# Masked attention of the second block: the value products of two heads issued in turn into the halves of one PSUM bank

## Chip, cores and metric

One Trainium2 chip, one core. The metric is the device time of one execution in microseconds (us), median of the timed runs. Its engines are PE (matrix products into PSUM), DVE (vector), ACT (scalar activations), POOL and SP (which issues the transfers). Each works through a queue of its own in a fixed order and waits on semaphores.

## What is computed

The model has two parts: a first block of two layers, and a second block of two hybrid layers on 256 tokens of width 1024. The change lies in the second block, in two of its three branches: A (block-wise causal attention) and B (attention to the best-scored positions). With 256 tokens each comes to softmax attention under a mask, 8 heads of 64, and its result is multiplied with an activated gate:

```python
    def one_block(qi):
        ...
        s_own = jnp.einsum('bhqd,bhkd->bhqk', qb, k_own) * scale
        m_own = jnp.broadcast_to(kpos_own[None, :] <= qpos[:, None], s_own.shape)
        ...
            p = masked_softmax(s_own, m_own).astype(v.dtype)
            o = jnp.einsum('bhqk,bhkd->bhqd', p, v_own)
...
    ya = moba_attention(qa, ka, va).reshape(b, s, BRANCH_WIDTH) * jax.nn.silu(a_g)
```

The third branch (four heads of 128 that attend to a memory) has no mask. The three results go through one projection each, are mixed and projected out.

## The kernel before, in words

Activations lie transposed: 128 channels on the partitions, 256 tokens along the free dimension. A linear product (`linear`) makes 128 output channels from eight tiles of 128 input channels. Weights and inputs are split into a high and a low half of fewer bits, and each of the eight tiles takes three matmuls (L1894, L1895, L1897), 24 in all. The weights arrive in a ring by DMA; ACT makes the high half of a piece of 128 x 512 (`split_hi`, L2229), DVE (L2475) or POOL (L2950) the low half. There is room for four such pieces (`NSPL = 4`), and ACT may write a fifth only when PE has used the first.

The order of the work is made by generators. `order()` yields steps, and each engine's program takes from a step what is its own, so every queue holds the same order. The attention of a branch is a generator too (`attend`), cut into pieces by `CUT`; the main line calls `pump()` after each linear product, which lets the attention go one piece further. I call a linear product with the piece behind it a slot. In the second block the main line works on the projections of branch B and on the 24 products of the mix (made in pairs by `gated_pair`, activations at L2427) while the attention of A and then that of B runs in its slots.

For a masked head a piece holds, in this order:

- `values`: three matmuls (L2171, L2172, L2173) of the values of the head (128 keys x 64 columns) with the turned probabilities, into 64 partitions of a bank of its own. Even heads take partitions 0 to 63, odd heads 64 to 127. The first matmul makes tokens 0 to 127, the second and third together tokens 128 to 255. These matmuls are in full fp32, and each appears as two passes in the trace;
- `probs_turn`: three transposes on PE (L2157) and a copy to SBUF on ACT (L2422);
- `scores` for two heads at once (L2146), every second slot. DVE adds the mask (L2836) and takes the largest value; ACT computes the exponents (L2415) in the next piece, and DVE divides by their sums (L2855, L2858).

With two heads to a score step, turns start two heads behind, and a head's values follow its turn by one slot: slot n holds values of head n-4, turn of head n-3. A branch takes twelve slots, n = 0 to 11. The two buffers for turned probabilities (`PT`) come free with the value products.

Behind the values stands the `sink` of the branch (in `branch_heads`): `gate_out` (L2911) multiplies 64 partitions of the bank with the gate, on DVE. After the next linear product `dual` splits the result into a high half (L2233, ACT) and a low half (L2480, DVE), which the branch's projection takes as inputs.

## Time and profile before

| | us |
|---|---|
| median of 3 timed runs | 2724.88 (2722.1 to 2724.93) |
| span of the profiled execution | 2720.2 |
| PE busy | 2591.6 (95%) |
| DVE busy | 1696.9 (62%) |
| ACT busy | 1218.9 (45%) |
| POOL busy | 666.8 (25%) |

The span is the profiled execution from its first to its last recorded instruction; the timed runs hold 4.7 us more around it. Shares of the span are means over stages that differ. For the attention one reads the stretches in which it runs: in layer 0 from 2208 us (first scores of A) to 2308 us (last values of B), in layer 1 from 2548 to 2649 us. A matmul's duration holds its way through the array, so the starts of two neighbours tell more than the duration of one.

### The profile page before, as it was taken

How to read it: one execution, taken by the hardware profiler on the slowest of the kernel's cores; microseconds unless marked ns; L12 is line 12 of the kernel's file. 1: busy time of each engine (PE TensorE's matmuls, PEld its weight loads, DVE VectorE, ACT ScalarE, POOL GpSimd, SP SyncE). 2: the span in 40 equal slices, each digit the busy share in tenths (PEclk: the TensorE clock that was granted, in tenths of full speed). 3: DMA queues.
4: the chain of work that ended last, by engine and by line, in shares of the span. 5: the costliest groups of instructions: out<-in, count | busy, mean ns of one | idle time of the engine just before them, and what ended most of it. 6: DMA issues, size and time to landing. Idle time of an engine off the chain costs nothing.

```text
span 2720.2 us, 43299 instructions
## 1 busy us (share of the span) xinstructions
PE 2591.6 (95%) x16792; PEld 2237.8 (82%) x16792; DVE 1696.9 (62%) x3011; ACT 1218.9 (45%) x2304; POOL 666.8 (25%) x604
## 2 busy tenths in 40 slices
PE   8999999997879999999999999999989999999998
PEld 5778887786777888787888887789988888989888
DVE  5776455898877666355654445665663567746666
ACT  4223323752153423323433224656545568555674
POOL 1011022003203111012111112121125543655335
PEclk9999999998889999999999999999999999999999
DMA  6554442220003453442443542335544443544434
GB/s 258 171 181 137 159 151 70 70 86 10 3 1 103 154 171 131 143 142 87 151 160 107 182 136 70 110 117 179 185 149 139 140 148 125 167 144 141 147 125 140
DMA packets 115868, 352.78 MB, mean 130 GB/s; under 512 B 12752, under 2 KB 14928, under 8 KB 115280
## 3 DMA queue, kind: packets, MB, share of 16 engines
q1 hardware_dynamic: 115664, 350.01, 38.2%
q8 instruction: 134, 2.20, 0.3%
q14 instruction: 70, 0.57, 0.1%
HBM read 348.91 MB, written 1.05 MB: 129 GB/s over the span
## 4 chain that ended last, share of the span: by engine, by line
PE 79%; DVE 7%; ACT 5%; DMA 3%; issue 2%; POOL 2%; SPq 1%; DVEq 0%; ACTq 0%; POOLq 0%
PE ps L1894 22%; PE ps L1897 21%; PE ps L1895 21%; DMA ring<-w_stream 2%; ACT spl L2229 1%; PE ps L1959 1%; PE ps L1936 1%; DVE big L2692 1%; DVE spl L2475 1%; PE ps L2146 1%; PE ps L1968 1%; PE ps L1906 1%; PE ps L1908 1%; PE ps L1907 1%; ACT big L2415 1%
## 5 line engine op out<-in xcount | busy, mean ns | idle before, releaser
L1894 PE MATMUL ps<-bigr,spl 128*128 128x256 f32 (+1 forms) x3880 | 1324.6, 341 | 35.9 <-DVE spl L2475 14.4
L1897 PE MATMUL ps<-bigr,spl 128*128 128x256 f32 (+1 forms) x3880 | 1303.4, 336 | 5.3 <-POOL bigr L2955 5.0
L1895 PE MATMUL ps<-bigr,spl 128*128 128x256 f32 (+1 forms) x3880 | 1301.0, 335 | 0.0
L2475 DVE TENSOR_TENSOR spl<-ring,spl 128x512 fp32r<-128x512 f32 x840 | 662.7, 795 | 665.2 <-ACT spl L2229 661.5
L2229 ACT ACTIVATE spl<-ring 128x512 fp32r<-128x512 f32 x1024 | 633.6, 627 | 811.5 <-PE ps L1897 619.6
L1894 PEld LDWEIGHTS ps<-bigr,spl 128*128 128x128 f32 x3880 | 740.2, 191 | 132.7 <-issue 28.8
L1897 PEld LDWEIGHTS ps<-bigr,spl 128*128 128x128 f32 x3880 | 739.9, 191 | 87.7 <-POOL bigr L2955 11.8
L1895 PEld LDWEIGHTS ps<-bigr,spl 128*128 128x128 f32 x3880 | 741.1, 191 | 73.9 <-issue 1.7
L2955 POOL TENSOR_TENSOR bigr<-work,bigr 128x512 fp32r<-128x512 f32 (+1 forms) x200 | 209.8, 1053 | 963.1 <-ACT bigr L2233 963.1
L2950 POOL TENSOR_TENSOR spl<-ring,spl 128x512 fp32r<-128x512 f32 x184 | 250.0, 1360 | 286.0 <-ACT spl L2229 285.3
L2233 ACT ACTIVATE bigr<-work 128x512 fp32r<-128x512 f32 (+2 forms) x240 | 123.4, 517 | 272.3 <-DVE work L2560 168.2
L2500 DVE SCALAR_TENSOR_TENSOR work<-big,small,work 128x512 f32<-128x512 f32 x175 | 125.9, 754 | 0.4
L2500 DVE SCALAR_TENSOR_TENSOR arow<-big,small,arow 128x512 f32<-128x512 f32 x161 | 115.1, 749 | 0.6
L2959 POOL TENSOR_TENSOR work<-work,X 128x512 f32<-128x512 f32 (+1 forms) x36 | 41.3, 1148 | 231.8 <-DVE X L2554 231.8
L2692 DVE SCALAR_TENSOR_TENSOR big<-big,prm 128x512 f32<-128x512 f32 x120 | 95.2, 834 | 0.0
L2560 DVE TENSOR_TENSOR work<-work,ps 128x512 f32<-128x512 f32 (+1 forms) x88 | 54.5, 619 | 54.4 <-PE ps L1897 41.4
L2253 ACT ACTIVATE work<-X 128x256 f32<-128x256 f32 (+1 forms) x80 | 39.3, 497 | 95.6 <-DVE X L2554 84.0
L2959 POOL TENSOR_TENSOR work<-work 128x512 f32<-128x512 f32 (+1 forms) x50 | 64.4, 1288 | 54.7 <-ACT work L2253 54.7
L1906 PE MATMUL ps<-spl,bigr 128*128 128x512 f32 (+1 forms) x128 | 51.7, 404 | 1.6 <-DVE spl L2475 1.0
L1968 PEld LDWEIGHTS ps<-cst,work 128*128 128x128 f32 x240 | 32.9, 202 | 24.5 <-POOL work L2959 7.0
L2554 DVE SCALAR_TENSOR_TENSOR X<-ps,small,X 128x256 f32<-128x256 f32 x80 | 35.5, 479 | 21.7 <-PE ps L1897 21.3
L2867 DVE TENSOR_TENSOR big<-big,work 128x256 f32<-128x256 f32 x52 | 30.8, 592 | 28.7 <-POOL big L3007 28.2
(309 smaller groups left out, 2432.3 us busy)
## 6 DMA issues: line engine op xcount, KB each, us to landing
ring<-w_stream SPq DMA_DIRECT2D x512, 512.0 KB, 3.4
big<-w_stream SPq DMA_DIRECT2D x256, 256.0 KB, 3.3
big<-w_stream SPq DMA_DIRECT2D x16, 512.0 KB, 11.6
X<-x_t SPq DMA_DIRECT2D x2, 1024.0 KB, 14.0
cst<-consts SPq DMA_DIRECT2D x1, 1537.5 KB, 7.1
X<-mem_t SPq DMA_DIRECT2D x1, 1024.0 KB, 5.7
out_t<-X SPq DMA_DIRECT2D x8, 128.0 KB, 2.2
prm<-params SPq DMA_DIRECT2D x1, 252.5 KB, 2.9
```

What stands on the lines that cost most here:

```text
L1894: pe.matmul(out, hi, x[0], start=k == 0, stop=False)
L1895: pe.matmul(out, lo, x[0], start=False, stop=False)
L1897: finish(pe.matmul(out, hi, x[1], start=False, stop=k == nk - 1), tile, key if k == nk - 1 else None)
L1906: pe.matmul(outs[i], src[0][:, a:b], hi, start=k == 0, stop=False)
L2229: act.activation(hi_half(h), raw_half(h), ACTF.Copy).then_inc(*sig("hi", h))
L2233: act.activation(hi, raw, ACTF.Copy).then_inc(*sig("dhi", u))
L2475: dve.tensor_tensor(lo_half(h), raw_half(h), hi_half(h), SUB).then_inc(*sig("lo", h, by="lo_dve"))
L2500: ins = dve.scalar_tensor_tensor(acc[s], slot, c, acc[s], MUL, ADD)
L2692: ins = dve.scalar_tensor_tensor(two(CF[m]), YP[m][:, :, j:j + 256], a, two(CF[m]), MUL, ADD)
L2950: pool.tensor_tensor(lo_half(h), raw_half(h), hi_half(h), SUB).then_inc(*sig("lo", h, by="lo_pool"))
L2955: pool.tensor_tensor(lo, raw, hi, SUB).then_inc(*sig("dlo", u, by="dlo_pool"))
L2959: ins = pool.tensor_copy(dst, src) if copy else pool.tensor_tensor(dst, dst, src, ADD)
```

## The change

Value products of masked heads are no longer issued one head at a time. When two heads have been turned, `values_two` takes one bank for both. It waits for both heads' copies, then issues each of the three matmuls for the first and for the second head in turn, so that neighbours in the queue write different halves of the partitions. One `sink` follows: one gate product over all 128 partitions, one split. The even head's value products move one slot back, to those of the odd head. Number and order of slots stay, and so do turns, scores and exponents. `values` keeps only the case without a mask.

```diff
+                def values_two(first, second):
+                    pair = [(it, u, pt) for it, (u, pt, _) in (first, second)]
+                    b, free, bi = banks.get()
+                    u = new()
+                    yield "values_two", u, pair, b, free
+                    for _, (_, _, pti) in (first, second):
+                        PT.give(pti, ("av", u))
+                    t = yield from first[0]["sink"](b[:, 0:L], ("av", u))
+                    banks.give(bi, t)
...
-                    if c:
+                    if len(c) > 1 and c[0][0]["mask"]:
+                        yield from values_two(c.pop(0), c.pop(0))
+                    elif c and not c[0][0]["mask"]:
                         yield from values(*c.pop(0))
...
-                            def sink(o, t, h=h, m=m, rows_=rows_):
+                            def sink(o, t, m=m):
                                 w, free, i = tmps.get()
                                 u = new()
-                                yield "gate_out", u, w[rows_, 0:L], o, G[m][rows_, :], [t, tG[m]] + free
+                                yield "gate_out", u, w[:, 0:L], o, G[m], [t, tG[m]] + free
 
                                 def parts():
-                                    x = yield from dual(w[rows_, 0:L], Y[m][0][rows_, :], Y[m][1][rows_, :], [("gate_out", u)] + fl + f_mn, "dve")
+                                    x = yield from dual(w[:, 0:L], *Y[m], [("gate_out", u)] + fl + f_mn, "dve")
...
-                    v = it["v"]
-                    pe.matmul(o[:, 0:128], v[0], pt[:, 0:128], start=True, stop=True)
-                    pe.matmul(o[:, 128:256], v[0], pt[:, 128:256], start=True, stop=False)
-                    ins = pe.matmul(o[:, 128:256], v[1], pt[:, 256:384], start=False, stop=True)
...
+            def values_two(u, pair, b, free):
+                w.all(free, done)
+                for it, turned, _ in pair:
+                    w.wait_ge(*done("ptc", turned))
+                    w.all(it["vneed"], done)
+                for k, at, q0 in ((0, 0, 0), (0, 128, 128), (1, 256, 128)):
+                    for it, _, pt in pair:
+                        ins = pe.matmul(b[it["rows"], q0:q0 + 128], it["v"][k], pt[:, at:at + 128], start=k == 0, stop=at != 128)
                 ins.then_inc(*sig("av", u))
```

Line numbers after the change are 12 to 16 higher: L1894, L1895 and L1897 become L1906, L1907 and L1909, and L2146, L2157 and the values L2158, L2169 and L2189.

PE, branch A of layer 0, from the end of the linear product ahead of slot 4 (values of head 0, turn of head 1, scores of heads 4 and 5), before:

```order
L1895 MATMUL ps<-bigr,spl 128x256
L1897 MATMUL ps<-bigr,spl 128x256
L2171 MATMUL ps<-big 64x128
L2172 MATMUL ps<-big 64x128
L2173 MATMUL ps<-big 64x128
L2157 MATMUL ps<-cst,big 128x128 x3
L2146 MATMUL ps<-big 128x128 x2
L2146 MATMUL ps<-big 128x256 x2
L1894 MATMUL ps<-bigr,spl 128x256
```

The same place after the change:

```order
L1907 MATMUL ps<-bigr,spl 128x256
L1909 MATMUL ps<-bigr,spl 128x256
L2169 MATMUL ps<-cst,big 128x128 x3
L2158 MATMUL ps<-big 128x128 x2
L2158 MATMUL ps<-big 128x256 x2
L1906 MATMUL ps<-bigr,spl 128x256
```

And the slot behind it, slot 5 (values of heads 0 and 1, turn of head 2), after the change:

```order
L1909 MATMUL ps<-bigr,spl 128x256
L2189 MATMUL ps<-big 64x128 x6
L2169 MATMUL ps<-cst,big 128x128 x3
L1906 MATMUL ps<-bigr,spl 128x256
```

Slot 4 has lost its value products, and slot 5 holds six of them in place of three.

ACT, branch A of layer 0, from the copy of head 2 (L2422) to the activations of the next pair of mix products, before (the copies of the turned probabilities are L2422, high halves of weights L2229, splits of gated results L2233):

```order
L2422 ACTIVATE big<-ps 128x384
L2229 ACTIVATE spl<-ring 128x512 x2
L2233 ACTIVATE bigr<-work 64x256
L2422 ACTIVATE big<-ps 128x384
L2229 ACTIVATE spl<-ring 128x512 x2
L2233 ACTIVATE bigr<-work 64x256
L2427 ACT_TABLE_LOAD
```

After:

```order
L2438 ACTIVATE big<-ps 128x384
L2245 ACTIVATE spl<-ring 128x512 x2
L2249 ACTIVATE bigr<-work 128x256
L2438 ACTIVATE big<-ps 128x384
L2245 ACTIVATE spl<-ring 128x512 x2
L2443 ACT_TABLE_LOAD
```

One of two splits is gone from ACT's queue, and the other is 128 partitions high. All else keeps its place.

## Rows read from the trace of the kernel before

**Rows 1.** The page's first part: engine, busy us, share of span, instructions.

```profile
span 2720.2 us, 43299 instructions
PE 2591.6 (95%) x16792; PEld 2237.8 (82%) x16792; DVE 1696.9 (62%) x3011; ACT 1218.9 (45%) x2304; POOL 666.8 (25%) x604
```

**Rows 2.** Waits of PE over the span: total us, times, longest us.

```profile
PE ps L1894 <- DVE spl L2475: 14.4, 15, 2.2
...
PE ps L2171 <- ACT big L2422: 6.2, 9, 0.9
```

**Rows 3.** Windows, two heads each; layer 0 A (third: its end), B; layer 1.

```profile
core 0: us, PE busy (x) PEld busy (x) DVE busy (x) ACT busy (x) POOL busy (x), PEclk, DMA share, GB/s
...
2224.06:2234.49 10.43, 9.64 (x74) 8.25 (x75) 6.86 (x19) 8.45 (x20) 2.55 (x2) 1.00 0.35 119
2234.49:2244.94 10.45, 9.66 (x74) 8.27 (x75) 7.80 (x22) 8.98 (x21) 2.89 (x2) 1.00 0.32 102
2244.94:2257.33 12.39, 12.39 (x99) 11.47 (x99) 8.98 (x14) 9.65 (x19) 5.12 (x4) 1.00 0.37 128
...
2278.23:2287.53 9.30, 9.30 (x74) 8.19 (x74) 7.65 (x22) 9.17 (x21) 2.54 (x2) 1.00 0.43 145
2287.53:2296.99 9.46, 9.41 (x76) 8.23 (x75) 8.66 (x21) 8.88 (x21) 2.89 (x2) 1.00 0.33 108
...
2564.27:2574.79 10.52, 9.65 (x75) 8.27 (x75) 6.56 (x20) 8.46 (x20) 2.57 (x2) 1.00 0.32 100
2574.79:2585.29 10.50, 9.64 (x74) 8.25 (x75) 7.48 (x21) 8.97 (x21) 2.58 (x2) 1.00 0.29 102
...
2618.95:2628.25 9.30, 9.30 (x74) 8.19 (x75) 7.36 (x21) 9.11 (x21) 2.88 (x3) 1.00 0.36 115
2628.25:2637.76 9.51, 9.40 (x75) 8.23 (x74) 7.49 (x20) 8.87 (x21) 2.56 (x3) 1.00 0.31 110
```

**Rows 4.** Timeline of PE, slot with value products and turn: start us, us, instruction.

```profile
2248.84 0.28 PE L1897 MATMUL ps<-bigr,spl 128*128 128x256 f32 x1
2249.05 0.43 PE L2171 MATMUL ps<-big 128*64 128x128 f32 x2
2249.32 0.38 PE L2172 MATMUL ps<-big 128*64 128x128 f32 x2
2249.54 0.38 PE L2173 MATMUL ps<-big 128*64 128x128 f32 x2
2249.85 0.55 PE L2157 MATMUL ps<-cst,big 128*128 128x128 f32 x3
2250.15 0.36 PE L1894 MATMUL ps<-bigr,spl 128*128 128x256 f32 x1
```

**Rows 5.** Timeline of PE, slot with a turn alone.

```profile
2219.16 0.28 PE L1897 MATMUL ps<-bigr,spl 128*128 128x256 f32 x1
2219.28 0.49 PE L2157 MATMUL ps<-cst,big 128*128 128x128 f32 x3
2219.53 0.36 PE L1894 MATMUL ps<-bigr,spl 128*128 128x256 f32 x1
```

**Rows 6.** Timeline of PE in the first block, products into two halves of a bank.

```profile
592.19 1.15 PE L2014 MATMUL ps<-big 128*64 128x64 f32 x32
593.17 0.39 PE L2023 MATMUL ps<-work,cst 128*64 128x256 f32 x2
```

**Rows 7.** Timeline of PE: value products of head 1 (A, B), head 7 of B.

```profile
2229.22 0.43 PE L2171 MATMUL ps<-big 128*64 128x128 f32 x2
...
2283.39 0.43 PE L2171 MATMUL ps<-big 128*64 128x128 f32 x2
...
2307.28 0.40 PE L2171 MATMUL ps<-big 128*64 128x128 f32 x2 [0.67 <-ACT big L2422]
...
2648.06 0.40 PE L2171 MATMUL ps<-big 128*64 128x128 f32 x2 [0.67 <-ACT big L2422]
```

**Rows 8.** Timeline of ACT: the copies of head 1, in A and in B.

```profile
2225.41 0.49 ACT L2422 ACTIVATE big<-ps 128x384 f32<-128x384 f32 x1 [0.46 <-PE ps L2157]
...
2280.98 0.50 ACT L2422 ACTIVATE big<-ps 128x384 f32<-128x384 f32 x1
```

**Rows 9.** Lines by form, 2200 to 2720 us: busy us, mean ns, idle before.

```profile
L2233 ACT ACTIVATE bigr<-work 128x256 fp32r<-128x256 f32 x36 | 14.7, 415 | 38.8 <-DVE work L2922 27.2 <-DVE work L2911 8.8 <-DVE work L2820 2.3
L2233 ACT ACTIVATE bigr<-work 64x256 fp32r<-64x256 f32 x32 | 13.1, 409 | 2.5 <-DVE work L2911 2.1
...
L2480 DVE TENSOR_TENSOR bigr<-work,bigr 64x256 fp32r<-64x256 f32 x32 | 22.3, 696 | 6.9 <-ACT bigr L2233 6.4
L2911 DVE TENSOR_TENSOR work<-ps,big 64x256 f32<-64x256 f32 x32 | 13.5, 421 | 1.8 <-PE ps L2173 0.8
L2911 DVE TENSOR_TENSOR work<-ps,big 128x256 f32<-128x256 f32 x4 | 1.7, 416 | 0.0
```

More of the change, by code:

```diff
@@ L2164, in values @@
                 w.all(it["vneed"], done)
-                if not it["mask"]:
-                    n = len(it["q"]) * 128
-                    for k, v in enumerate(it["v"]):
-                        ins = pe.matmul(o, v, pt[:, k * n:(k + 1) * n], start=k == 0, stop=k == len(it["v"]) - 1)
-                else:
-                    v = it["v"]
-                    pe.matmul(o[:, 0:128], v[0], pt[:, 0:128], start=True, stop=True)
-                    pe.matmul(o[:, 128:256], v[0], pt[:, 128:256], start=True, stop=False)
-                    ins = pe.matmul(o[:, 128:256], v[1], pt[:, 256:384], start=False, stop=True)
+                n = len(it["q"]) * 128
+                for k, v in enumerate(it["v"]):
+                    ins = pe.matmul(o, v, pt[:, k * n:(k + 1) * n], start=k == 0, stop=k == len(it["v"]) - 1)
+                ins.then_inc(*sig("av", u))
+            def values_two(u, pair, b, free):
[6 more added lines that the diff above has]
+                        ins = pe.matmul(b[it["rows"], q0:q0 + 128], it["v"][k], pt[:, at:at + 128], start=k == 0, stop=at != 128)
                 ins.then_inc(*sig("av", u))
@@ L2212, in tensor_program @@
                 gram, gate_rows, unit_turn, q_decay, level_p, level_u, u_values, w_keys, scan_v, scan_s, scan_own, head_turn,
-                scores, probs_turn, values, rope, index_weights, index_turn, index_heads)})
+                scores, probs_turn, values, values_two, rope, index_weights, index_turn, index_heads)})
         def scalar_program(act, w):
```

## Prediction

> **What bounds the kernel now.** I read the page's busy times first: the matrix engine (PE) is busy for 2591.6 of 2720.2 us, DVE for 62% of the span and ACT for 45% [rows 1]. So time taken from PE is worth having, unless another engine holds PE at that place. The second view is PE's waits over the whole span. The longest lie outside the attention; one of those that the change touches is there: the value products of L2171 wait for ACT's copy of the turned probabilities (L2422), 6.2 us in 9 waits [rows 2]. The third view is the windows of the stretch itself. I cut the masked attention of both layers into periods of two heads, from one even head's value products to the next even head's. There PE is busy 9.3 to 9.7 us of 9.3 to 10.5, and ACT, 45% over the span, is busy 8.4 to 9.2 [rows 3]. This is the view that decides: in the eight periods in which scores and exponents are still being made, ACT is almost as full as PE. After the last exponents of a branch ACT has slack: 9.65 of 12.39 us.
>
> **Part 1, value products on PE.** A slot is one linear product of 24 matmuls, then one step of the attention. In a slot with value products and a turn, the last L1897 starts at 2248.84, the first L2171 at 2249.05, the turn (L2157) at 2249.85, and the next linear product at 2250.15: 1.31 us [rows 4]. In a slot with a turn alone the same two points are 2219.16 and 2219.53: 0.37 us [rows 5]. The value products of one head therefore cost 1.31 - 0.37 = 0.94 us of PE, more than their own six passes, since a change of form before and after them is paid too. Each branch has eight such slots; the change leaves four, each with two heads. Four branches (A and B, two layers) make 16 emptied slots: 16 x 0.94 = 15.0 us off.
>
> What comes back is the dearer slot that remains. One head is six passes of 0.11 us (two in each of the three rows, 0.22 us apart [rows 4]), 0.65 us in all. If the two halves run side by side, the second head costs next to nothing; if they don't, it costs 0.65 us. No row of the attention shows two halves of columns in turn, but another place does: L2014 writes products of 128 x 64 by turns into the two halves of one bank, 32 passes from 592.19 to 593.17, where the next line starts [rows 6]. That is 31 ns a pass, or 61 ns for two. Half of the 0.11 us that 128 columns take is 55 ns for 64 columns (an estimate), so two halves cost 1.11 times one. Six pairs of 0.65 us then cost 0.07 us more: 16 x 0.07 = 1.1 us. The bounds are 0 and 0.65 us per pair, and I take 0.07, the nearest row in form (same 128 x 64 weights, same two halves, one bank). PE's own share: 15.0 - 1.1 = 13.9 us.
>
> The Trainium skill, page "TensorE: Matmul & The Clock Gate", section "Why this matters for your kernels", gives less for column tiles: three tiles together ran 2.38 times as fast, not three times. Taken as an estimate of the same efficiency for two tiles, twelve passes would take 0.82 us in place of 0.72, and the sum would lose 1.6 us (2710.3). The trace speaks for less loss: 1.11 at L2014, on this chip and in this number format.
>
> **Part 2, the wait for ACT's copy.** The even head's copy lies in ACT's queue behind the exponents of the next pair, and its value products followed one slot later. Now they follow two slots later, with the odd head's. Of the 6.2 us in 9 waits, the two last heads' 0.67 us each (B of either layer) remain: no linear product lies between the last turn and the last value products, before or after [rows 2, 7]. The other seven go: 6.2 - 1.3 = 4.9 us.
>
> A wait is added: the pair now needs both copies. The odd head's copy is the later one. Before, it was done at 2225.90 and used at 2229.22 in A, and at 2281.48 and 2283.39 in B [rows 7, 8]. PE will come to it earlier by 0.94 us, in A by 0.8 more, so 1 us and more is left. I cost it at nothing. Behind the waiting products stand, on PE, a turn and the next linear product; on DVE the product with the gate, and behind that the low half of a weight tile (L2475).
>
> **Part 3, gate products and splits.** 32 gate products (L2911, DVE) become 16, and a row of 128x256 takes as long as one of 64x256: 416 against 421 ns. The same holds for the first half of the split (L2233, ACT): 415 against 409 ns [rows 9]. So DVE sheds 16 x 0.42 us and 16 second halves of 0.70 us, 18 us in all, and ACT 16 x 0.41 = 6.6 us. DVE is the bound nowhere in these stretches [rows 3], so its share is costed at nothing. ACT's is what lets PE keep its gain: each period of two heads has 0.41 us less for ACT.
>
> **Part 4, what ACT takes back.** Per period PE sheds 0.94 - 0.07 = 0.87 us, and in A the wait besides (period less PE's busy time, 0.8 to 0.9 us). In B the periods were 9.30, 9.46, 9.30 and 9.51 us, so PE's new length is 8.43 to 8.64; ACT had 9.17, 8.88, 9.11 and 8.87, now 8.46 to 8.76 [rows 3]. In the first period of B ACT is 0.33 us longer than PE, in the second about level; so 0.3 x 2 = 0.6 us over both layers. In A PE's busy 9.64 to 9.66 less 0.87 comes to about 8.8, ACT's to 8.04 to 8.57: no excess. That would hold if the engines only had to be equal in sum. They are also tied to each other: ACT makes the high halves of the weights (L2229), at most four tiles ahead of PE, and makes none while it loads its tables and computes exponents. PE will stand at some of those. The bound from below is 0; from above PE keeps only what ACT sheds (rival 1). An estimate near the lower end, by the nearest periods (the two of B, where both engines were full and PE still waited under 0.2 us): 0.25 us x 8 periods = 2.0 us. Taken back: 2.6 us.
>
> **Sum.** 13.9 + 4.9 - 2.6 = 16.2 us. The profiled execution spans 2720.2 us and the median of the timed runs is 2724.88; the 4.7 us around the span are not touched. Forecast: 2724.9 - 16.2 = **2708.7 us**, a span of about 2704. After the last value products the kernel goes on with the branch products, PE bound as before, so what is won there is not given back.
>
> **Rivals.**
> 1. ACT holds the score periods. PE waits for high halves of weights, and each of the eight periods gains only ACT's 0.41 us; the waits for copies turn into waits for weights. For it: ACT at 9.17 of 9.30 us. Against it: in A ACT stood idle for 1.5 to 2 us of each period [rows 3]. Time: 8 x 0.41 = 3.3, and the four ends of branches, where ACT has slack, 4 x 2 x 0.87 = 7.0; gain 10.3, 2714.6 us.
> 2. The halves don't run side by side, for instance since both products add into one bank. Then every pair costs 0.65 us more in place of 0.07: 15.0 - 10.4 + 4.9 = 9.5 us, hardly bound by ACT any more; 2715.4 us. Against it stands L2014.
> 3. Both at once: 3.3 for the eight periods and 4 x 2 x 0.29 = 2.3 for the ends; gain 5.6, of which any further loss leaves nothing to be measured; 2719.3 us or a little over.
> 4. Slower. The place is the new wait of the pair for the odd head's copy (L2422 on ACT). In B that copy stands behind a table load and two activations of the gates, and it had 1.9 us to spare. If ACT falls back by more than that, every pair waits; at 1.2 us of wait per pair (16 x 1.2 = 19) the change wins nothing. At 1.6 us, and with DVE held behind the gate product, the time is 2724.9 + 16 x 1.6 - 13.9 - 4.9 = 2731.7 us. Against it: ACT has less to do, not more.
>
> **How the numbers follow.** Forecast as summed: 0.69. Rival 1: 0.17. Rival 2: 0.06. Rival 3: 0.05. Rival 4: 0.03. The forecast's own range runs from nothing taken back and a further 2 us of waits for weights gone as DVE sheds its 18 us (2704) to 5 us taken back (2711). The 8 in 10 need rival 1 with it: 2703.5 to 2715.5. A measurement of this kernel can tell about 0.2%, 5.4 us, from no change. Faster by more: forecast, rivals 1 and 2, 0.92. Within: rival 3, 0.05. Slower: 0.03.
>
> **What would show it.** In the trace after, the six value products of a pair stand in one line, x192 passes in all, and two records start within some 10 ns of each other; the line's first start to the turn is 0.8 to 0.95 us (1.4 if rival 2 is right). The wait for L2422 before the value products falls from 6.2 us to about 1.3. The periods of two heads come to 8.5 to 9.0 us; 8.9 to 10.0 with waits of L1894 for weights would be rival 1. Wrong altogether would be a wait for L2422 before most pairs.

## The result and the profile after

The changed kernel takes 2700.76 us (median of four runs, 2693.34 to 2701.71), the kernel before 2723.49 in the same set: ratio 0.9919, 95% interval [0.9901, 0.9937]. In a second set it came to 2700.36 against 2717.66, ratio 0.9931 [0.9915, 0.9947]. By the medians the gain is 22.7 us in the first set and 17.3 in the second, by the ratios 22 and 19. Forecast were 16.2, and the time lies below the low end of the range (2703.5).

The first part of the page of the changed kernel: engine, busy time, share of the span, instructions.

```profile
span 2698.5 us, 43190 instructions
PE 2575.5 (95%) x16792; PEld 2229.2 (83%) x16792; DVE 1680.0 (62%) x2979; ACT 1210.2 (45%) x2288; POOL 667.4 (25%) x604
```

Against [rows 1] PE has the same 16792 matmuls and is busy 16 us less, the span is 21.7 us shorter, DVE has 32 instructions fewer and ACT 16.

Where did it go? I take the masked attention as a stretch of its own, in each layer from one fixed matmul of the linear products ahead of A's attention (the same in number in every kernel) to the first matmul after B's last value products. The lengths are worked out from start times of matmuls in the profiled executions:

```
                         layer 0  layer 1   both    all the rest of the span
before                    100.32   100.98  201.30   2518.9
after                      90.76    91.05  181.81   2516.7
after, profiled again      90.74    91.01  181.75   2516.1
```

The stretch gives 19.5 us, and in the one repeat it came out 0.06 us shorter. The rest is the same code. It gave 2.2 us more here, and across all kernels of this study it ran from 2512.0 to 2527.6 us. So differences of a few us are read from the stretch below, and the timed ratios stand beside them.

The windows of the changed kernel from one pair's value products to the next: layer 0 A (three), B (two), layer 1 A (two), B (two). The last scores on PE (L2158) fall into the first period of a branch; ACT's exponents for them fall into the second. Columns as in [rows 3].

```profile
2227.74:2236.14 8.40, 8.40 (x75) 7.60 (x74) 5.80 (x14) 8.34 (x20) 2.67 (x3) 1.00 0.32 113
2236.14:2243.99 7.85, 7.75 (x67) 7.16 (x66) 6.50 (x18) 7.79 (x20) 2.23 (x3) 1.00 0.39 134
2243.99:2251.35 7.36, 7.36 (x67) 7.06 (x66) 3.48 (x5) 5.46 (x11) 3.40 (x3) 1.00 0.67 204
2276.38:2284.77 8.39, 8.39 (x75) 7.59 (x74) 5.95 (x16) 8.33 (x20) 2.65 (x2) 1.00 0.42 143
2284.77:2292.24 7.47, 7.43 (x68) 7.09 (x67) 5.76 (x13) 7.41 (x19) 2.65 (x2) 1.00 0.38 117
2557.41:2565.81 8.40, 8.40 (x75) 7.60 (x74) 6.42 (x15) 8.17 (x20) 2.60 (x3) 1.00 0.40 131
2565.81:2574.25 8.44, 7.61 (x67) 7.10 (x66) 7.58 (x19) 8.38 (x20) 2.51 (x2) 1.00 0.39 121
2606.54:2614.93 8.39, 8.39 (x75) 7.59 (x74) 6.84 (x19) 8.33 (x20) 2.66 (x3) 1.00 0.44 148
2614.93:2622.57 7.64, 7.45 (x67) 7.09 (x67) 5.11 (x14) 7.58 (x19) 2.38 (x2) 1.00 0.36 106
```

A period was 9.30 to 10.5 us [rows 3]. Now the first of each branch is 8.39 or 8.40 us, with PE busy throughout, and the second 7.47 to 8.44. The second has the same matmuls for PE as the third of A (x67), which takes 7.36 us; over the four branches the second periods are 2.0 us longer than that, most of all in A of layer 1, with PE at 7.61 of 8.44 us. ACT is busy for all but 0.06 us of seven of these eight periods and all but 0.23 us of the other: it has next to no idle time left there.

PE's waits of the changed kernel in the two stretches (us in total, times, longest; layer 0 first).

```profile
PE ps L1906 <- DVE spl L2491: 1.2, 2, 0.9
PE ps L2189 <- ACT big L2438: 0.7, 1, 0.7
...
PE ps L1906 <- POOL spl L2966: 1.9, 2, 1.0
PE ps L2189 <- ACT big L2438: 0.9, 2, 0.7
```

The wait for ACT's copies was 6.2 us in 9 times [rows 2] and is 1.6 in 3. The waits for low halves of weights (`spl`) are 3.1 us, where the same view of before has 2.2. By the starts of matmuls two such waits are new and cost 1.25 us: 0.26 in A of layer 0 and 0.99 in A of layer 1, both in the second period. The longer one, on PE and POOL, and ACT's two high halves ahead of it:

```profile
2570.60 1.14 ACT L2245 ACTIVATE spl<-ring 128x512 fp32r<-128x512 f32 x2
```

```profile
2571.30 1.28 POOL L2966 TENSOR_TENSOR spl<-ring,spl 128x512 fp32r<-128x512 f32 x1 [5.56 <-ACT spl L2245]
```

```profile
2572.63 0.39 PE L1906 MATMUL ps<-bigr,spl 128*128 128x256 f32 x1 [0.83 <-POOL spl L2966]
```

POOL had been idle for 5.56 us and began 0.08 us after the first of ACT's two (done at 2571.22). So this low half is late because its high half is: ACT had gone from 2565.19 to 2570.60 through two table loads, two activations, the exponents of two heads and a copy.

The timeline of PE around one pair in the changed kernel (start, duration, instruction).

```profile
2284.56 0.28 PE L1909 MATMUL ps<-bigr,spl 128*128 128x256 f32 x1
2284.77 0.88 PE L2189 MATMUL ps<-big 128*64 128x128 f32 x12
2285.58 0.55 PE L2169 MATMUL ps<-cst,big 128*128 128x128 f32 x3
2285.88 0.36 PE L1906 MATMUL ps<-bigr,spl 128*128 128x256 f32 x1
```

From the last linear matmul to the next one: 1.32 us for twelve passes and a turn, against 1.31 for six and a turn [rows 4]. From the first value product to the turn it is 0.81 us in place of 0.80, and in the single records neighbours of the two heads start 6 to 8 ns apart. The second head is all but free.

The gate work by form in the changed kernel, 2200 us to the end (busy us, mean ns).

```profile
L2249 ACT ACTIVATE bigr<-work 128x256 fp32r<-128x256 f32 x52 | 21.2, 411 | 37.9 <-DVE work L2938 23.3 <-DVE work L2927 11.8 <-DVE work L2836 2.3
L2496 DVE TENSOR_TENSOR bigr<-work,bigr 128x256 fp32r<-128x256 f32 x16 | 15.5, 970 | 3.8 <-ACT bigr L2249 3.7
L2927 DVE TENSOR_TENSOR work<-ps,big 128x256 f32<-128x256 f32 x20 | 8.4, 420 | 5.8 <-PE ps L2189 5.8
```

Product and first half cost per pair what they cost per head [rows 9]. The second half is 970 ns, where one head took 696: that is no price of the wider tile, as experiments 5 and 6 show.

### The profile page after: what moved, and what is told of

Its sections match the earlier page's. It is cut to its first block, busy times and chain, and to the rows that moved or that the text cites. A ratio compares the mean times of both kernels' runs of the same rounds, so it can differ in the third digit from the quotient of the medians.

```text
span 2698.5 us, 43190 instructions
## 1 busy us (share of the span) xinstructions
PE 2575.5 (95%) x16792; PEld 2229.2 (83%) x16792; DVE 1680.0 (62%) x2979; ACT 1210.2 (45%) x2288; POOL 667.4 (25%) x604
## 4 chain that ended last, share of the span: by engine, by line
PE 80%; DVE 8%; ACT 5%; DMA 3%; issue 2%; POOL 2%; SPq 0%; DVEq 0%; ACTq 0%; POOLq 0%
PE ps L1906 22%; PE ps L1909 22%; PE ps L1907 21%; DMA ring<-w_stream 2%; PE ps L1971 1%; ACT spl L2245 1%; PE ps L1948 1%; DVE big L2708 1%; DVE spl L2491 1%; PE ps L1980 1%; PE ps L2158 1%; PE ps L1918 1%; PE ps L1920 1%; PE ps L1919 1%; PE ps L2195 1%
## 5 line engine op out<-in xcount | busy, mean ns | idle before, releaser
L1906 PE MATMUL ps<-bigr,spl 128*128 128x256 f32 (+1 forms) x3880 | 1325.2, 342 | 36.0 <-DVE spl L2491 13.4
L1909 PE MATMUL ps<-bigr,spl 128*128 128x256 f32 (+1 forms) x3880 | 1304.5, 336 | 5.5 <-POOL bigr L2971 5.3
L1907 PE MATMUL ps<-bigr,spl 128*128 128x256 f32 (+1 forms) x3880 | 1301.7, 336 | 0.0
L2491 DVE TENSOR_TENSOR spl<-ring,spl 128x512 fp32r<-128x512 f32 x840 | 663.5, 796 | 661.2 <-ACT spl L2245 657.7
L1906 PEld LDWEIGHTS ps<-bigr,spl 128*128 128x128 f32 x3880 | 740.6, 191 | 131.2 <-issue 28.4
L1909 PEld LDWEIGHTS ps<-bigr,spl 128*128 128x128 f32 x3880 | 740.5, 191 | 87.8 <-POOL bigr L2971 11.7
L1907 PEld LDWEIGHTS ps<-bigr,spl 128*128 128x128 f32 x3880 | 741.4, 191 | 74.1 <-issue 1.7
L2249 ACT ACTIVATE bigr<-work 128x512 fp32r<-128x512 f32 (+1 forms) x224 | 116.7, 524 | 270.0 <-DVE work L2576 169.3
L1980 PE MATMUL ps<-cst,work 128*128 128x1 f32 x240 | 33.6, 257 | 16.7 <-POOL work L2975 6.8
L2570 DVE SCALAR_TENSOR_TENSOR X<-ps,small,X 128x256 f32<-128x256 f32 x80 | 35.5, 479 | 21.7 <-PE ps L1909 21.2
```

Source lines behind the costliest of these rows:

```text
L1906: pe.matmul(out, hi, x[0], start=k == 0, stop=False)
L1907: pe.matmul(out, lo, x[0], start=False, stop=False)
L1909: finish(pe.matmul(out, hi, x[1], start=False, stop=k == nk - 1), tile, key if k == nk - 1 else None)
L1980: ins = pe.matmul(b[:, t:t + 1], ap[:, 128 * t:128 * t + 128], P("ones")[:, 0:1], start=i == 0, stop=i == len(squares) - 1)
L2249: act.activation(hi, raw, ACTF.Copy).then_inc(*sig("dhi", u))
L2491: dve.tensor_tensor(lo_half(h), raw_half(h), hi_half(h), SUB).then_inc(*sig("lo", h, by="lo_dve"))
```

## Experiments

All times of the stretch are for both layers, as in the table above; "+" is longer than the changed kernel's 181.81. The theory at the start was the prediction's: PE's own time in the slots is what is won. The rival was that queues of ACT and DVE carry part of it.

**1. The same kernel again.**

> The changed kernel again, to weigh where its gain lies. In its first trace the four attention stretches hold 19.5 us of the gain (9.6 in layer 0, 9.9 in layer 1), and the timed runs showed 22.7 us. If the rest is chance between executions, this gives a gain of 19.5 us, a ratio of 0.9928, and again 19 to 20 us in the stretches from the first scores of A to the last value products of B. If something outside the attention gained too, the ratio stays at 0.9917 or below, and the trace shows 2 to 3 us gained at the same place outside as in the first trace.

Measured 2700.36 us, ratio 0.9931 [0.9915, 0.9947]; stretch 181.75. The result stands, and the stretch is a sharper measure than the time.

**2. The halves not in turn.** The six passes of the even head first, then those of the odd one; all else as changed.

```diff
-                for k, at, q0 in ((0, 0, 0), (0, 128, 128), (1, 256, 128)):
-                    for it, _, pt in pair:
+                for it, _, pt in pair:
+                    for k, at, q0 in ((0, 0, 0), (0, 128, 128), (1, 256, 128)):
```

> As the changed kernel, but the six value products of a pair are issued head by head (three of the even head, then three of the odd) in place of by turns. Theory 'PE is the bound and the halves overlap wholly': a pair then costs six passes more of 0.11 us, its block grows from 0.81 to about 1.43 us, and since ACT stays below PE all of it is seen: 16 x 0.62 = 10 us of the gain are lost; some 10 us faster than before remain. Rival 'ACT is the bound in the score periods, its lighter queue brought the gain': PE's longer blocks lie beside ACT's work there, and at most the eight pairs of the branch ends show, 5 us or less lost.

Measured 2703.69 us, ratio 0.9943 [0.9927, 0.9958]; stretch 184.99, +3.2. PE's timeline around one pair of this kernel:

```profile
2284.64 0.28 PE L1909 MATMUL ps<-bigr,spl 128*128 128x256 f32 x1
2284.85 1.14 PE L2189 MATMUL ps<-big 128*64 128x128 f32 x12
2285.92 0.55 PE L2169 MATMUL ps<-cst,big 128*128 128x128 f32 x3
```

The pair takes 1.07 us, not 0.80 + 0.65 = 1.45. The single records fall into two rows of starts, the second 0.275 us behind the first, each going on at 0.109 us a pass: the two heads, each in its half. So two halves overlap even when one head's products are all issued ahead of the other's; the strict turn is worth 0.27 us a pair, 4.3 us in sum, of which 3.2 are seen. The expectation of 10 us lost fell, since it took the pair to grow by 0.62 us. What is not seen is missing in the second periods: the first and third periods of the branches grew by 0.25 to 0.27 us, the second by 0.14 at most. There something other than PE's own work sets the length.

**3. One part each.** Two kernels take the merged gate work out again. The first leaves the products in turn in one bank, but gives each head its own gate product and split:

```diff
-                    t = yield from first[0]["sink"](b[:, 0:L], ("av", u))
-                    banks.give(bi, t)
+                    ts = []
+                    for it, _ in (first, second):
+                        ts.append((yield from it["sink"](b[it["rows"], 0:L], ("av", u))))
+                    banks.give(bi, *ts)
```

> As the changed kernel, with the value products by turns in one bank, but with a gate product and a split of 64 partitions for each head, as before the change. It gives DVE 16 x 0.42 us and 16 second halves back, and ACT 16 x 0.41 = 6.6 us. Theory 'PE is the bound': ACT's load in a score period goes from 8.3 to 8.7 us against 8.39 of PE, so at most 0.3 us in each of eight periods, 0 to 2.5 us lost. Rival 'ACT's lighter queue brought the gain': 6 us or more lost.

Measured 2705.6 us, ratio 0.9951 [0.9934, 0.9969]; stretch 187.18, +5.4.

The other takes the kernel before and only issues the even head's value products a slot later, ahead of the odd head's, with banks, gate products and splits of their own:

```diff
-                    if c:
+                    if len(c) > 1 and c[0][0]["mask"]:
+                        yield from values(*c.pop(0))
+                        yield from values(*c.pop(0))
+                    elif c and not c[0][0]["mask"]:
                         yield from values(*c.pop(0))
```

> The kernel before with one part of the change: the even head's value products wait one slot and stand directly ahead of the odd head's; each head keeps its bank, its gate product and its split, nothing goes by turns. Theory 'PE is the bound': an emptied slot gives 0.94 us, the other grows by six passes of 0.11 us, so 16 x 0.29 = 4.6 us, and the waits for the even heads' copies go, 4.7 us: 9.3 us faster than before, the same as the run with head by head within 1 us. Rival 'ACT's lighter queue brought the gain': ACT has its full load here, so 4 us or more slower than the run with head by head.

Measured 2709.77 us, ratio 0.9966 [0.9953, 0.9978]; stretch 192.15, that is 9.2 us shorter than before, and 7.2 us longer than the kernel of experiment 2, whose pairs take the same 1.07 us on PE. By the expectation this speaks for the rival. Since each head here has lines of its own, the timeline of one pair also shows the overlap by line:

```profile
2229.67 0.43 PE L2174 MATMUL ps<-big 128*64 128x128 f32 x2
2229.93 0.27 PE L2175 MATMUL ps<-big 128*64 128x128 f32 x1
2229.94 0.32 PE L2174 MATMUL ps<-big 128*64 128x128 f32 x1
2230.04 0.27 PE L2175 MATMUL ps<-big 128*64 128x128 f32 x1
```

The second L2174 is the odd head's first product. It starts ahead of the second pass of the even head's L2175, and ahead of the even head's L2176 (2230.15), which the program issues before it.

So the steps are: products of two heads in one slot 9.2 us; one bank and strict turns, with the gate work still double, 5.0 more (to 187.18); one gate product and one split, 5.4 more. The 5.0 us are not the turns alone: the kernel with a bank for each head also waits for ACT's activations of the mix gates (L2430) behind the last scores of B, 1.6 us in layer 0 and 2.0 in layer 1, and no kernel in which a pair shares a bank does. Why was not tried. The last was costed at nothing on DVE and as a relief on ACT. PE's waits in layer 0 of the kernel with two gates say where it lies:

```profile
PE ps L1908 <- DVE spl L2493: 4.5, 5, 1.4
PE ps L2191 <- ACT big L2440: 0.9, 1, 0.9
```

The low halves of weights come late: 4.5 us, against 1.2 in the changed kernel. They stand in DVE's queue behind the second gate product, and so start after POOL's subtraction instead of ahead of it (experiment 5 has the rows of such a case). In layer 1, where POOL makes the low halves that PE stands at, the loss is 1.6 us of the 5.4, and there POOL was idle until ACT's high half was done: that part is ACT's.

**4. The gate work alone, in the kernel before.** Value products stand where they stood, one head to a slot, but a pair shares a bank, one gate product and one split.

```diff
-                    b, free, bi = banks.get()
+                    if it["mask"] and it["rows"].start == 0:
+                        held[:] = banks.get()
+                        b, free, bi = held
+                    elif it["mask"]:
+                        b, free, bi = held[0], [], held[2]
+                    else:
+                        b, free, bi = banks.get()
...
+                    if it["mask"] and it["rows"].start == 0:
+                        return
-                    t = yield from it["sink"](o, ("av", u))
+                    t = yield from it["sink"](b[:, 0:L] if it["mask"] else o, ("av", u))
...
-                                yield "gate_out", u, w[rows_, 0:L], o, G[m][rows_, :], [t, tG[m]] + free
+                                yield "gate_out", u, w[:, 0:L], o, G[m], [t, tG[m]] + free
...
-                                    x = yield from dual(w[rows_, 0:L], Y[m][0][rows_, :], Y[m][1][rows_, :], [("gate_out", u)] + fl + f_mn, "dve")
+                                    x = yield from dual(w[:, 0:L], *Y[m], [("gate_out", u)] + fl + f_mn, "dve")
```

> The kernel before with part 3 of the prediction alone: the value products stand where they stood, one head to a slot, but both heads of a pair write into the two halves of one bank, with one gate product and one split for both. PE's work is that of the kernel before. Theory that the gate work counts only once PE has become short: in the kernel before a period is 9.30 to 9.51 us in B with PE full, so nothing is won there, and of A's 10.4 to 10.5 us at most some tenths per period: 0 to 2 us faster than before. Theory that ACT's and DVE's queues set the pace in the kernel before too: what two gate products cost in the changed kernel (2705.6 - 2700.4 = 5.2 us) is won here as well, 4 to 6 us faster than before. Slower than before, if the one bank held for two slots is missed by someone.

Measured 2716.62 us against 2721.51, ratio 0.9984 [0.9974, 0.9993]; stretch 199.41, 1.9 us shorter than before. PE's waits in the stretch (layer 0, layer 1) are nearly those of before, 6.2 us for copies in 9 times [rows 2]:

```profile
PE ps L2181 <- ACT big L2432: 2.4, 4, 0.8
PE ps L1904 <- DVE spl L2485: 1.2, 2, 0.9
...
PE ps L2181 <- ACT big L2432: 3.4, 5, 0.9
PE ps L1904 <- POOL spl L2960: 1.1, 1, 1.1
```

0.4 us of the 1.9 are these. The rest is in the waits of PE's weight loads (PEld) for ACT's activations of the mix gates, at the first matmul behind a turn or behind scores. First the kernel before, layer 0 and layer 1, then this one, where both layers show the same line:

```profile
PEld ps L1894 <- ACT big L2427: 0.9, 3, 0.4
...
PEld ps L1894 <- ACT big L2427: 1.1, 3, 0.5
```

```profile
PEld ps L1904 <- ACT big L2437: 0.3, 1, 0.3
```

By the starts of matmuls that is 1.45 us, in six places. In the first of them ACT's activation started 1.13 us after the start of the linear product's last matmul in the kernel before, and 0.83 here: one split less stands ahead of it. The changed kernel has lost the same waits. The same edit is worth 1.9 us here and 5.4 us once PE has become shorter; so it counts mostly, but not only, then.

**5. Which queue: ACT or DVE?** Three kernels load one engine of the changed kernel at a time. For ACT, the first half of each pair's split in four pieces, as here, then in eight:

```diff
-                act.activation(hi, raw, ACTF.Copy).then_inc(*sig("dhi", u))
+                n = 4 if eng == "pair" else 1
+                step = hi.shape[-1] // n
+                for i in range(n):
+                    ins = act.activation(hi[:, i * step:(i + 1) * step], raw[:, i * step:(i + 1) * step], ACTF.Copy)
+                ins.then_inc(*sig("dhi", u))
```

> The changed kernel with more work for ACT alone: the first half of each pair's split is made in four pieces of 64 columns. That is about 0.45 us more of ACT in a period, the same as the second split of the kernel with two gate products, while DVE has nothing more. Theory that ACT's load sets what a period can be: ACT 8.29 + 0.45 = 8.74 us against PE's 8.39, so 8 x 0.35 = 2.8 us slower than the changed kernel, up to 4 with waits. Theory that the loss of 5.2 us with two gate products came from DVE's queue: 0 to 1 us slower.

> The same with eight pieces of 32 columns: about 1.1 us more of ACT in a period, nothing more for DVE. If ACT's load sets the period: 8.29 + 1.1 = 9.4 us against PE's 8.39, so 8 x 1.0 = 8 us slower than the changed kernel, 7 to 10 with waits. If ACT has slack that the sums do not show: under 4 us slower.

The pieces, by form, in the kernel of four and in that of eight (busy us, mean ns):

```profile
L2252 ACT ACTIVATE bigr<-work 128x64 fp32r<-128x64 f32 x64 | 11.0, 245 | 3.0 <-DVE work L2931 3.0
```

```profile
L2252 ACT ACTIVATE bigr<-work 128x32 fp32r<-128x32 f32 x128 | 16.9, 218 | 3.0 <-DVE work L2931 3.0
```

The pieces overlap: they start 0.15 and 0.12 us apart, and the busy time counts an overlap once. By it ACT has 11.0 / 16 - 0.41 = 0.28 us more per pair, and 16.9 / 16 - 0.41 = 0.65, some 60% of what was expected (0.45 and 1.1). Four pieces: 2703.43 us, ratio 0.9930 [0.9913, 0.9946]; stretch 183.13, +1.3. Eight: 2707.24 us, ratio 0.9946 [0.9934, 0.9959]; stretch 185.87, +4.1. Of 4.5 and 10.4 us put on ACT, PE pays 1.3 and 4.1. In both kernels the first period of every branch stays at 8.39 to 8.41 us; it is the second that grows (B of layer 0: 7.47, 8.04, 8.77). PE's waits in layer 0 with eight pieces:

```profile
PE ps L2189 <- ACT big L2442: 2.3, 2, 1.3
PE ps L1906 <- DVE spl L2495: 1.6, 3, 0.9
```

In B the second period grows by 0.57 and 1.30 us, just what the two pairs ahead of its end put on ACT; in A it grows by less (0.16 and 0.54 in layer 0, 0.01 and 0.35 in layer 1). So ACT falls behind during a branch and PE pays in the second period, 2.5 of the 4.1 us at copies of the last pairs and the rest at low halves. ACT's load doesn't set each period, as expected, but in B it sets the first two together; what falls on the ends of the branches finds room there (ACT is busy 5.46 of 7.36 us in the third window of A above). The expectations of 2.8 and 8 us were about twice what was paid, because the load put on ACT was some 60% of what was thought: with 0.28 and 0.65 us the same sum, (8.29 + load - 8.39) x 8, gives 1.4 and 4.4 us. These runs speak for ACT's load, not against it.

For DVE, the pair's gate product and second half in two pieces of 64 rows:

```diff
-                dve.tensor_tensor(t, o, G, MUL).then_inc(*sig("gate_out", u))
+                dve.tensor_tensor(t[0:64, :], o[0:64, :], G[0:64, :], MUL)
+                dve.tensor_tensor(t[64:128, :], o[64:128, :], G[64:128, :], MUL).then_inc(*sig("gate_out", u))
...
+                if eng == "pair":
+                    w.wait_ge(*done("dhi", u))
+                    dve.tensor_tensor(lo[0:64, :], raw[0:64, :], hi[0:64, :], SUB)
+                    dve.tensor_tensor(lo[64:128, :], raw[64:128, :], hi[64:128, :], SUB).then_inc(*sig("dlo", u, by="dlo_dve"))
```

> The changed kernel with more work for DVE alone: gate products and second halves of the pairs' splits are each made in two pieces of 64 rows (the gate product of the memory heads too), which is 0.42 + 0.70 = 1.1 us more of DVE in a period, as in the kernel with two gate products; ACT has nothing more. DVE is busy 6 to 7 us of 8.4 in a period, so if busy time alone counts: 0 to 0.5 us slower than the changed kernel. If the loss of 5.2 us with two gate products came from low halves of weights that stand behind these instructions in DVE's queue: 2.5 to 5 us slower.

Measured 2711.25 us, ratio 0.9962 [0.9950, 0.9975]; stretch 185.61, +3.8. That is DVE's share of experiment 3's 5.4 us. With the 1.3 us of the four pieces, which put on ACT about what a second split does (0.28 us a pair; a split is followed after 0.3 us), it makes 5.1, nearly all of it. The ratio went up by 0.0031 against experiment 1, some 8 us; the half of it that lies outside the stretch was not followed. In layer 0 PE's waits are

```profile
PE ps L1906 <- DVE spl L2491: 4.0, 6, 0.9
PE ps L2189 <- ACT big L2438: 0.7, 1, 0.7
```

and one row of DVE's queue there, with POOL's of the same moment, explains part of them:

```profile
2240.40 0.43 DVE L2932 TENSOR_TENSOR work<-ps,big 64x256 f32<-64x256 f32 x1
2240.86 1.75 DVE L2491 TENSOR_TENSOR spl<-ring,spl 128x512 fp32r<-128x512 f32 x1
```

```profile
2240.77 1.29 POOL L2971 TENSOR_TENSOR spl<-ring,spl 128x512 fp32r<-128x512 f32 x1 [5.29 <-ACT spl L2245]
```

DVE's subtraction of a low half (L2491) takes 0.69 us in all 563 cases of the changed kernel in which POOL does nothing meanwhile (median 692 ns, longest 696), and 1.00 us on average, up to 1.78, in the 293 in which a POOL instruction overlaps it. Here it began 0.09 us behind POOL's and ended 0.55 us after it. In the changed kernel itself the same low half goes ahead of POOL's, and the pair's second half is caught instead:

```profile
2233.23 0.68 DVE L2491 TENSOR_TENSOR spl<-ring,spl 128x512 fp32r<-128x512 f32 x1
2233.95 1.41 DVE L2496 TENSOR_TENSOR bigr<-work,bigr 128x256 fp32r<-128x256 f32 x1
```

```profile
2233.69 1.39 POOL L2966 TENSOR_TENSOR spl<-ring,spl 128x512 fp32r<-128x512 f32 x1 [5.29 <-ACT spl L2245]
```

The gate product, which reads one operand from PSUM, takes 418 ns with and without POOL. The Trainium skill, page "SBUF — State Buffer", section "SBUF: two separate sides" with its part "Who interferes with whom", says that a DVE instruction with two SBUF inputs and a POOL instruction that reads SBUF lock each other out of a shared port, and that an operand from elsewhere avoids it. The trace agrees with both halves of that (0.69 against up to 1.78 us; 418 ns in either case).

**6. Is it POOL, or DVE's length?** POOL makes every second low half in this part of the program. Two kernels give all of them to DVE within the masked attention: the changed kernel, and the one with DVE's pieces.

```diff
                     if n < len(slots) and slots[n]:
+                        if slots[n][0]["mask"]:
+                            pos["pool"] = False
                         exponents = yield from scores(slots[n])
...
+                pos["pool"] = pool
```

> The changed kernel, but within the masked attention DVE makes all low halves of the weights; POOL, which made every second one, makes none there. In the trace of the changed kernel DVE's subtractions of low halves take 0.69 us where POOL does nothing, and up to 1.78 us (mean 1.00) where a subtraction of POOL runs at the same time. About 44 subtractions of POOL move to DVE, 30 us over four stretches of 42 us in which DVE is busy some 30 us; so DVE comes to about 37 of 42 us in each, and each subtraction should take 0.69 us. Theory that DVE and POOL hold each other up: PE's waits for low halves (1.2 us in layer 0, 1.9 us in layer 1) go, 0 to 2 us faster than the changed kernel. Theory that DVE's busy time is what counts: it has 7 us more in each stretch, so more waits, 2 to 6 us slower.

> The kernel with gate products and second halves of the pairs' splits in two pieces of 64 rows on DVE, now with no low halves of weights on POOL within the masked attention. With POOL at work the two pieces cost 3.8 us of the attention (185.61 against 181.81 us). If that came from subtractions of DVE that were moved on top of POOL's (0.86 us later in the queue, then 1.75 us long), the two pieces cost under 1.5 us here, against the kernel without POOL. If it came from DVE's queue being long, they cost 3.8 us or more, since the queue is longer still.

Without POOL: 2699.45 us, ratio 0.9919 [0.9905, 0.9932]; stretch 180.75, 1.1 us shorter than the changed kernel. DVE makes 44 more subtractions, 30 us at 0.69 each, yet over the span it is busy only 3.7 us longer (1683.7 against 1680.0): what it makes is no longer held up. One slot of DVE's there shows both low halves at 0.64 to 0.69 us and the pair's second half at 0.42, the same as the gate product:

```profile
2227.06 0.42 DVE L2930 TENSOR_TENSOR work<-ps,big 128x256 f32<-128x256 f32 x1
2227.39 1.28 DVE L2494 TENSOR_TENSOR spl<-ring,spl 128x512 fp32r<-128x512 f32 x2
2228.59 0.42 DVE L2499 TENSOR_TENSOR bigr<-work,bigr 128x256 fp32r<-128x256 f32 x1
```

With DVE's pieces: 2705.14 us, ratio 0.9939 [0.9925, 0.9953]; stretch 183.33, 2.6 us longer than without them. That lies between the two expectations (under 1.5, 3.8 or more). In A of layer 0, where the caught subtraction stood, the pieces cost 2.1 us with POOL and 0.7 without, so there POOL made most of it; in A of layer 1 they cost nothing with POOL and 0.7 without. There the changed kernel waits 1.0 us for POOL's low half behind ACT's late high half; DVE makes the same low half in 0.68 us where POOL took 1.28, the wait is 0.5 us (the second period falls from 8.44 to 7.91), and with POOL it may have covered the pieces. Why the pieces still cost 2.6 us is not settled: PE's waits grow for low halves and for ACT's copies alike.

The last kernel gives the second half of the pair's split to POOL instead.

```diff
-                                    x = yield from dual(w[:, 0:L], *Y[m], [("gate_out", u)] + fl + f_mn, "dve")
+                                    x = yield from dual(w[:, 0:L], *Y[m], [("gate_out", u)] + fl + f_mn)
```

> The changed kernel with the second half of each pair's split on POOL in place of DVE: DVE has 16 x 0.97 us less to do, POOL about 16 x 0.7 us more or above, beside its two low halves of 1.3 us per period. If DVE's work in line is what PE waits for: 0 to 2 us faster than the changed kernel. If DVE and POOL hold each other up: no gain or 1 to 3 us slower, since POOL's time on top of DVE's subtractions grows.

Measured 2702.81 us, ratio 0.9931 [0.9918, 0.9945]; stretch 181.79, the changed kernel's to 0.02 us. DVE's 15.5 us less bring nothing, and POOL's more cost nothing. So of DVE's load it is not the sum that counts. The gate product's pieces of experiment 5 stand ahead of a low half, this instruction behind one; that this is what makes the difference is argued, not shown.

The kernel without POOL in the masked attention is the shortest in the stretch. Its timed ratio cannot be told from the changed kernel's.

## Why the prediction was right or wrong

The direction and the mechanism were right. What failed was the sum: 16.2 us were forecast and the stretch gave 19.5, because what ACT takes back and the dearer slot were put too high and one wait had no term; and the base and the range took no account of the rest of the span. The terms, one by one:

- **Emptied slots, 15.0 us**: right. A slot with a pair and a turn is 1.32 us, so sixteen slots of 0.94 us are gone.
- **The dearer slot, 1.1 us**: mis-sized. It is 16 x 0.01 = 0.1 us [rows 4 against 1.32 us]. L2014's products of 64 columns [rows 6] were the wrong row to scale from: their pair costs 61 ns, and I read the loss as a share (1.11) that carries over to passes of 128 columns. It doesn't. The estimate that the prediction made from the Trainium skill's figure for column tiles would have put the pair at 0.82 us of passes in place of 0.72; at 0.81 us a pair against 0.80 for one head, first product to turn, no loss of that kind is seen.
- **The wait for ACT's copy, 4.9 us**: right, 6.2 - 1.6 = 4.6. The new wait for the odd head's copy is not among PE's waits except at the ends of branches.
- **What ACT takes back, 2.6 us**: the step that failed most, and in its size, not its mechanism. PE does stand for high halves that ACT makes late, through the low halves made from them: 1.25 us more than before, 0.26 and 0.99 in the second periods of A. That is half of what was put there. The 0.6 us for the first periods of B didn't come: their window before held five of ACT's weight splits (L2229), by their start times, where a period needs four, so some 0.5 us too much was read, twice. And the balance was struck period by period and against ACT's busy time, while what ACT is short of gathers up to the second period.
- **A wait without a term, 1.45 us.** The 0.41 us that ACT sheds was seen only as room for PE's gain. It also stood in ACT's queue ahead of the activations of the mix gates, for which PE waited 1.45 us in six places (experiment 4). With it, 14.9 + 4.6 - 1.25 + 1.45 = 19.7, against 19.5 in the stretch; 0.2 us are not placed.
- **Gate work, nothing for DVE**: wrong for the changed kernel, though the sum did not suffer. Once PE is shorter it carries 5.4 us (experiment 3), 3.8 of them through DVE's queue by experiment 5 and most of the rest through ACT's. I had read "DVE is the bound nowhere" from its busy share; but PE waits for one instruction in DVE's queue, the low half of a weight tile, and that needs no full engine. Of the 696 ns for the second half [rows 9], too, a good part was waiting for POOL: 414 ns on average in the 20 cases beside no POOL instruction, 1167 in the other 12.
- **The rivals.** ACT holding the score periods was priced at 0.41 us won per period, and the first ones won 0.9 (B: 9.30 to 8.39) to 2.0 (A: 10.43 to 8.40). But it was not wrong for the second ones: the period with PE far from full waited for a low half that was late because ACT's high half was, and more work on ACT in experiment 5 lengthened these periods and hardly any other. Halves that don't run side by side are refuted by 0.81 us a pair, and by experiment 2 even for products that are not in turn. The gain without the turns and without shared gate work is 9.2 us, close to rivals 1 and 2 in size, for other reasons.
- **The range.** Its low end allowed 4 us over the forecast within the stretch, and nothing for the rest. The stretch alone would give 2724.9 - 19.5 = 2705.4, inside the range. The other 4.6 us lie outside the change. The time around the span is 1.7 to 2.2 us in every run that lists both, not the 4.7 that I took; so the profiled execution before took some 2722 us, as the second of the three timed runs did, and the forecast was built on 2724.88. And the rest of the span was 2.2 us shorter in the one after. The same code there spread over 15 us in this study, and three larger sets of the kernel before had medians of 2717.66, 2720.85 and 2721.51 us. From a base of three runs that lay 3 to 7 us high the range had no room for that. On which side of it the time fell is in part chance.

## What to carry to other kernels

An engine that is far from full can still set the pace through one instruction: look in its queue for what the bound engine waits for, and count what stands ahead of it, with the state of the engine it shares a port with. Then go one step further back: a low half can be late because the high half that it is made from is. Balance two engines over the whole stretch in which one can fall behind and catch up, not over windows cut at the marks of the other, and take the load from starts or busy time, since a sum of durations counts overlaps twice. And a term costed at nothing is best tried by itself both in the old kernel and in the new: here the same edit was worth 1.9 us in one and 5.4 us in the other.

## What the runs showed of the hardware

- Products into the two halves of columns overlap without being issued in turn: the second head's first pass started 0.275 us after the first's, ahead of passes of the first head that the program issues earlier, and twelve passes of 128 columns took 1.07 us; in turn 0.81, one head alone 0.80.
- A subtraction of DVE with both operands in SBUF takes 0.69 us for 128 x 512 and up to 1.78 beside one of POOL; a product that reads PSUM takes 418 ns either way.
- With 44 of these subtractions moved from POOL to DVE, DVE was busy 3.7 us longer, not 30.
- An ACT copy of 128 x 256 takes 411 ns, a piece of 64 columns 245 and one of 32 columns 218; in a row the pieces start 0.15 and 0.12 us apart, so that four took 0.69 us in all and eight 1.06.
